# A last block's gathers put in order of halves of 64 tokens, and the second network of its first half run beside the third block

## What was changed

The last block's experts are gathered for its first 64 tokens and then for its last 64, each gather with 64 tokens and two experts of each. Its sums go into 256 columns of eight array tiles of TensorE. The first half is treated as a block of its own (number 4) in the second network: it shares the weight tiles of block 2 from tick 18 of the last 49 on, except for q, k and v, for which block 2 has had its tiles before. The second half (number 5) passes through the network after the last gather. A product for 64 tokens is made as two of 256 columns, one in each half of the output's partitions. The choice of experts takes six ticks per head instead of eight from tick 142 on. The outputs of block 2 and of the first half are stored at the end, just before those of the second half.

The diff, cut to its core:

```diff
-POST = [(0, 1), (2,), (3,)]
+HALVES = (NB, NB + 1)
+POST = [(0, 1), (2, HALVES[0]), (HALVES[1],)]
...
+LATE = 49
+FIRST_HALF = 17
+def late_rows(g):
+    b, h = g
+    rows = [[] for _ in range(LATE)]
+    def put(r, *steps):
+        rows[r] += steps
+    at = {(b, u): 6 + 2 * u for u in range(n_units(b))}
+    at.update({(h, u): FIRST_HALF + 7 + 2 * u for u in range(n_units(h))})
+    end = at[h, n_units(h) - 1]
+    for (k, u), r in at.items():
+        put(r + 6 - (r == end), ("zv", k, u))
+    for (k, u), r in at.items():
+        put(r + 4, ("zt", k, u))
+    t = FIRST_HALF + 1
+    put(t + 1, ("hx", h))
+    put(t + 2, ("qt", h))
+    put(t + 4, ("kt", h))
+    put(t + 14, ("yb", b), ("yb", h))
+    put(t + 17, ("yo", b))
+    put(t + 19, ("yo", h))
+    put(t + 26, ("mt", b), ("mt", h))
+    for k, u in at:
+        put(at[k, u] + 2, ("ze", k, u))
+    for k, u in at:
+        put(at[k, u] + 1, ("zd", k, u))
+    put(FIRST_HALF, ("ldhalf",), ("hu", h))
+    put(t + 12, ("sg", b))
+    put(t + 13, ("sg", h))
+    for k, u in at:
+        put(at[k, u], ("zs", k, u))
+    put(t + 8, ("ln", b))
+    put(t + 9, ("l2", b), ("ln", h))
+    put(t + 10, ("l2", h))
+    put(t + 15, ("ya", b))
+    put(t + 18, ("ya", h))
+    for i, pair in enumerate(pairs_of(tiles("q2", (b,)) + tiles("k2", (b,)) + tiles("v2", (b,)))):
+        put(i, *pair)
+    own = tiles("q2r", (h,)) + tiles("k2r", (h,)) + tiles("v2", (h,))
+    both = [s for name in ("vb", "ub", "zb", "za") for s in tiles(name, g)]
+    for gate, up in (("gb", "ud"), ("ga", "ua")):
+        for c in range(2):
+            both += tiles(gate, g, c) + [(up, g, c, i) for i in range(2)]
+    for i, pair in enumerate(pairs_of(own + both)):
+        put(t + i, *pair)
+    for i, pair in enumerate(pairs_of(tiles("wo", g, 0) + tiles("wo", g, 1))):
+        put(t + 27 + i, *pair)
+    return rows
...
-        row = {4: [("fin", b - 1)], 5: [("fd", b - 1), ("store", b - 1)]}.get(n, [])
+    fill += [[("ud", g, 0, i) for i in range(2)], [], [("ud", g, 1, 0)], [("ud", g, 1, 1)]]
+    between = {0: ("hx", b), 1: ("ln", b), 2: ("l2", b), 3: ("sg", b), 4: ("yb", b)}
+    k, h = POST[1]
+    more = {3: [("fin", k)], 4: [("fd", k), ("fin", h)], 5: [("fd", h)]}
+    for n in range(n_units(b) + 3):
+        row = []
         for lag, names in ((3, ("zv",)), (2, ("zt",)), (1, ("zd", "ze"))):
-            if 0 <= n - lag < n_units:
+            if 0 <= n - lag < n_units(b):
                 row += [(name, b, n - lag) for name in names]
         if n in between:
             row.append(between[n])
-        if n < n_units:
-            row += [("zp", b, n // 2)] * (n % 2 == 0) + [("zl", b, n)]
-        rows.append(row + fill[n])
+        if n < n_units(b):
+            row.append(("zs", b, n))
+        rows.append(row + more.get(n, []) + [s for k in fill[2 * n:2 * n + 2] for s in k])
     rows += [[("ya", b)], [("yo", b)]] + [[("ua", g, c, i) for i in range(2)] for c in range(2)]
     for h in range(2):
         rows += [[("mh", b, h)]] + [[("wo", g, c, 2 * h + i) for i in range(2)] for c in range(2)]
-    return rows + [[("fl", b)]]
+    return rows + [[("store", k) for k in POST[1]], [("fl", b)]]
...
+DENSE = PER_HEAD * 17 + 6
+def chosen_part(k):
+    if k < DENSE:
+        return k // PER_HEAD + LEAD, k % PER_HEAD
+    return 17 + LEAD + 1 + (k - DENSE) // 6, (k - DENSE) % 6
...
-    spread(second_rows((2,)), 3 * PER_BLOCK + 15, n, ticks)
+    for k, row in enumerate(late_rows(POST[1])):
+        ticks[n - LATE + k] += row
...
-        g = k // PER_HEAD + LEAD
-        if g < HEADS and k % PER_HEAD < 6:
-            out.append(("tk", g // HP, g % HP, k % PER_HEAD))
+        g, part = chosen_part(k)
+        if g < HEADS and part < 6:
...
+        def gather_column(n):
+            if n < GATHERS - SLOTS:
+                return n % (2 * SLOTS)
+            n -= GATHERS - SLOTS
+            return SLOTS * ((NB - 1) % 2) + TOP * (n % (SLOTS // 2) // PER_HEAD) + TG * (n % PER_HEAD) + n // (SLOTS // 2)
...
+            def product(ps, b, rows_, w, start, stop):
+                if b not in HALVES:
+                    return mm(ps[:, :], rows_, w, start, stop)
+                for q in range(2):
+                    last = mm(ps[side(q), 0:H], rows_, w[:, H * q:H * (q + 1)], start, stop)
+                return last
...
+                if b == NB - 1:
+                    m, final = k // (PER_BLOCK // 2) % 2, (k + 1) % (PER_BLOCK // 2) == 0
+                    if k % (PER_BLOCK // 2) == 0:
+                        for q in range(4):
+                            for r in range(2):
+                                mm(psum_y[r][quarter(q), H * m:H * (m + 1)], ident[:, quarter(2 * m + r)], h1[:, b, H * q:H * (q + 1)],
+                                   True, False)
+                    pe.wait_ge(mix_ready, k + 1)
+                    for i in range(BATCH):
+                        n = BATCH * k + i
+                        for q in range(4):
+                            for r in range(2):
+                                last = mm(psum_y[r][quarter(q), H * m:H * (m + 1)], mix_w[k % 2][side(r), i, :],
+                                          uv_rows[side(r), n % RING, D + H * q:D + H * (q + 1)], False, final and i == BATCH - 1)
+                    last.then_inc(uv_free, BATCH)
+                    return
...
+            def half_scales(b):
+                m = half_index(b)
+                j = slice(m, m + 1)
+                if is_last((b,)):
+                    scratch = junk
+                else:
+                    scratch = sc_words
+                    act.wait_ge(idx_ready, HP * (NB - 1))
+                for q in range(4):
+                    last = fn(half_rows_at(scratch, b, q, 1), psum_y[1][quarter(q), H * m:H * (m + 1)], ACT.Copy)
+                last.then_inc(y_copied, 1)
+                act.wait_ge(y_copied, 2 * m + 2)
...
+            def fold(dst, src, ready):
+                step(V.tensor_copy(half_sw[side(0), 0, 0:src.shape[1]], src[side(1), :]))
+                step(V.tensor_copy(half_sw[side(1), 0, 0:src.shape[1]], src[side(0), :]))
+                last = V.tensor_tensor(dst, src, half_sw[:, 0, 0:src.shape[1]], ALU.add)
+                if ready:
+                    last.then_inc(ready, 1)
+                else:
+                    step(last)
+            def half_rows_up(b):
+                m = half_index(b)
                 dve.wait_ge(uv_free, gather_y(b))
+                if is_last((b,)):
+                    dve.wait_ge(ld_l, 16)
+                    dve.wait_ge(b_full, B_AT[("hu", HALVES[0])])
+                else:
+                    dve.wait_ge(ld_u, 32)
+                    dve.wait_ge(b_full, B_AT[("n3", 2)])
+                scratch = junk if is_last((b,)) else sc_words
+                for q in range(4):
+                    last = V.tensor_copy(half_rows_at(scratch, b, q, 0), psum_y[0][quarter(q), H * m:H * (m + 1)])
+                last.then_inc(y_copied, 1)
+                dve.wait_ge(y_copied, 2 * m + 2)
                 for c in range(2):
+                    r = cell(b, c)
+                    weights = uv_rows[r, (GATHERS - RING) % RING, W * c:W * (c + 1)] if is_last((b,)) else w1_half[r, :]
+                    V.tensor_tensor(an[r, 0:W], scratch[r, 0:W], weights, ALU.mult).then_inc(u_ready, 1)
+                ps = cut(bank()[:, :], 4, P)
+                for c in range(2):
+                    last = V.tensor_tensor(turned((b,))[:, 4 * c:4 * c + 4, :], ps[:, :, cell(b, c)],
+                                           normg2[:, 4 * c:4 * c + 4].unsqueeze(2).broadcast_to([P, 4, TOK]), ALU.mult)
+                emptied(last)
+                dve.wait_ge(sq_done, m + 1)
+                fold(half_tot[:, m, :], half_ss[:, m, :], ss_ready)
...
-                    pool.wait_ge(idx_ready, n // TOP + 1)
+                head = gather_column(n) // TOP + HP * (n // SLOTS // 2 * 2)
+                if n % PER_HEAD == 0:
+                    pool.wait_ge(idx_ready, head + 1)
                 if n >= RING:
                     pool.wait_ge(uv_free, -(-(n - RING + 1) // BATCH) * BATCH)
```

More of the change, by code:

```diff
@@ L1 @@
+import itertools
 import math
@@ L22 @@
 W = 512
+H = W // 2
 HA, DH = 4, 64
@@ L64, with rows_of, first_row, width @@
 ROWS_2 = {"q2r": 0, "k2r": 1, "v2": 2, "za": 3, "ub": 4, "vb": 5, "zb": 6}
-def heads_per_unit(b):
-    return max(1, 4 // (b + 1)) if b != 2 else 1
+def rows_of(b):
+    return TOK if b in HALVES else P
+def first_row(b):
+    return P * (NB - 1) + TOK * (b - HALVES[0]) if b in HALVES else P * b
+def width(g):
+    return sum(rows_of(b) for b in g)
+def nth(b):
+    return b if b in HALVES else b + 1
+def end_row(b):
+    return first_row(b) + rows_of(b)
+def heads_per_unit(b):
+    return 4 // (b + 1)
+def n_units(b):
+    return H2 // 2 if b in HALVES else H2 // heads_per_unit(b)
+def unit_width(b):
+    return end_row(b) * (1 if b in HALVES else heads_per_unit(b))
 def unit_heads(b, u):
@@ L77, in units2 @@
 def units2(g):
```

(260 more changed lines are left out.)

431 lines of the change are left out of this document (223 added, 208 removed).

## The computation

```python
# first network, its last part: each token chooses 8 heads x 16 experts out of 128 x 128
u = u_table[experts]
hid = gelu(einsum('nkd,nd->nk', u, xb)) * gates
h = h + einsum('nk,nkd->nd', hid, v_table[experts])
x = rmsnorm(h, final_norm_w)
# second network
proj = rmsnorm_2(x, norm_g) @ w_in        # q k v z_a u_b v_b z_b: 512 columns each; g_a g_b: 1024 each
y_a = stick_breaking_attention(q, k, v) * silu(z_a)         # causal, over all earlier tokens, 8 heads of 64
y_b = spatial_gating(gelu(u_b), gelu(v_b), ...) * silu(z_b) # mixes tokens within 128, chunks of 64 causal
merged = sigmoid(g_a) * (y_a @ w_up_a) + sigmoid(g_b) * (y_b @ w_up_b)
out = rmsnorm_2(x + merged @ w_out, final_norm_g)
```

## Where the time went without the edit

| what | value |
|---|---|
| median of three runs | 1939.88 us (1939.05 to 1944.24) |
| the profiled execution's own time | 1942.81 us, span 1941.0 us |
| busy TensorE matmul, VectorE, ScalarE, GpSimd | 1504.6, 1325.4, 664.0, 608.9 us |
| DMA | 729.28 MB, 376 GB/s over the span |
| chain that ended last | TensorE 36%, DMA 29%, VectorE 22% |
| last sum of gathered rows ends (timeline) | 1801.14 us from the span's start |

### Its profile

How to read it: one execution, slowest core, us unless ns; L and a number is a source line. 1 busy time by engine, 2 the same in 40 slices (tenths; PEclk the granted TensorE clock), 3 DMA queues, 4 the chain that set the end, 5 groups by cost and what they waited for, 6 DMA issues and landing times.

```text
span 1941.0 us, 23897 instructions
## 1 busy us (share of the span) xinstructions
PE 1504.6 (78%) x8598; PEld 759.7 (39%) x8598; DVE 1325.4 (68%) x3538; ACT 664.0 (34%) x1236; POOL 608.9 (31%) x529
## 2 busy tenths in 40 slices
PE   7986777667788876777378978788985768767998
PEld 7565443225354433234045424332333223222453
DVE  4347777865789897875876578876766569744242
ACT  3223424333344255232241233521221245311472
POOL 1003323433243343433433333342333334422000
PEclk9988997679898988789589997679987985699999
DMA  6549999999998998999999999999999999999863
GB/s 227 178 139 412 416 417 418 420 417 417 396 416 344 396 417 337 388 419 416 421 410 410 418 418 405 361 404 418 419 417 370 417 418 406 421 417 413 321 233 121
DMA packets 128853, 729.28 MB, mean 376 GB/s; under 512 B 14688, under 2 KB 15872, under 8 KB 63200
## 3 DMA queue, kind: packets, MB, share of 16 engines
q0 software_dynamic: 74272, 537.80, 67.7%
q1 hardware_dynamic: 54464, 189.97, 25.6%
HBM read 725.61 MB, written 2.10 MB: 375 GB/s over the span
## 4 chain that ended last, share of the span: by engine, by line
PE 36%; DMA 29%; DVE 22%; issue 6%; ACT 5%; POOL 1%; SPq 0%; DVEq 0%; POOLq 0%; ACTq 0%
PE pa L928 20%; DMA uv_rows<-in_peer_uv,small 18%; DMA wbuf<-in_wt 11%; PE pb L928 9%; DVE uv_rows L2055 8%; PE py L928 7%; ACT area L1380 2%; ACT L1374 2%; POOL uv_rows L2301 1%; DVE tk L2064 1%; DVE tk L2065 1%; DVE area L2154 1%; ACT small L1380 1%; DVE small L2042 1%; DVE tk L2005 1%
## 5 line engine op out<-in xcount | busy, mean ns | idle before, releaser
L2301 POOL DMA_INDIRECT uv_rows<-in_peer_uv,small x512 | 601.5, 1175 | 1164.4 <-PE py L928 946.2
L2055 DVE CUSTOM_DVE_ANT_0 uv_rows<-uv_rows,xrep 128x1024 f32<-128x1024 f32 x512 | 615.0, 1223 | 205.4 <-DMA uv_rows<-in_peer_uv,small 200.2
L928 PE MATMUL py<-uv_rows,tk 64*32 64x512 f32 x4096 | 354.1, 755 | 278.4 <-DVE tk L2065 275.8
L928 PE MATMUL pa<-wbuf,area 128*128 128x512 f32 (+2 forms) x784 | 349.4, 596 | 46.0 <-DMA wbuf<-in_wt 43.2
L1380 ACT ACTIVATE small<-small 128x2 f32<-128x2 f32 (+4 forms) x327 | 70.3, 216 | 864.0 <-DVE small L2055 833.3
L1374 ACT ACT_TABLE_LOAD x250 | 320.8, 1283 | 5.4 <-DVE small L2187 1.0
L928 PE MATMUL pa<-area,wbuf 128*128 128x256 f32 (+2 forms) x1280 | 241.0, 348 | 21.8 <-issue 11.9
L928 PEld LDWEIGHTS pa<-area,wbuf 128*128 128x128 f32 x1280 | 206.7, 203 | 80.8 <-issue 43.9
L928 PEld LDWEIGHTS pa<-wbuf,area 128*128 128x128 f32 (+1 forms) x784 | 136.8, 192 | 258.0 <-issue 180.0
L928 PEld LDWEIGHTS py<-uv_rows,tk 64*32 64x32 f32 x4096 | 50.8, 115 | 426.3 <-DVE tk L2065 375.3
L928 PE MATMUL pb<-wbuf,area 128*128 128x512 f32 x304 | 152.6, 648 | 22.5 <-DMA wbuf<-in_wt 17.6
(11 more groups left out here) (255 smaller groups left out, 1233.1 us busy)
## 6 DMA issues: line engine op xcount, KB each, us to landing
wbuf<-in_wt SPq DMA_DIRECT2D x300, 512.0 KB
uv_rows<-in_wt SPq DMA_DIRECT2D x36, 512.0 KB, 5.5
uv_rows<-in_peer_uv,small POOLq DMA_INDIRECT x512
wbuf<-in_skT SPq DMA_DIRECT2D x11, 256.0 KB
h<-in_x SPq DMA_DIRECT2D x4, 512.0 KB
an<-in_x SPq DMA_DIRECT2D x3, 512.0 KB
out<-h SPq DMA_DIRECT2D x3, 512.0 KB, 8.3
area<-in_finw SPq DMA_DIRECT2D x2, 512.0 KB, 8.8
```

The costliest lines, as they stand in the source:

```text
L928: return nc.tensor.matmul(o, l, r, start=start, stop=stop, skip_group_check=True)
L2055: last = V.tensor_tensor_reduce(uv_rows[:, n % RING, 0:D], uv_rows[:, n % RING, 0:D], xrep[:, b % 2, n % TG, :], 1.0, 0.0, ALU.mult, ALU.a ...
L2301: nc.gpsimd.indirect_dma_start(uv_rows[:, n % RING, :], None, t["peer_uv"], bass.IndirectOffsetOnAxis(ap=expert_ids[:, c:c + 1].bitcast(U3 ...
```

## A guess before measuring

The prediction took the DMA to bound the kernel until the last gather, and loads instead of TensorE to bound the end after the change: 1939.9 - 56 + 15 + 5 = 1904 us, between 1890 and 1925 us.

## Measured

New time over old: 0.9964, so close to no change.

The changed kernel takes 1933.45 us (median of 16 runs) against 1940.26 us of the kernel before (16 runs): ratio 0.9964, 95% interval 0.9955 to 0.9972. The forecast was 1904 us, with a range from 1890 to 1925 us. The profiled execution has a span of 1934.7 us.

A forecast was written before the change was run, and what follows sets the result against it.

The forecast's parts named there:

- 56 us of gain behind the last gather: After the last sum of gathered rows: halving the tokens shortens the end from 140 to about 84 us, a gain of 56 us.
- 20 us of cost ahead of it: Ahead of the last sum: 15 us for 12 more tiles and perhaps 5 us of new waits.
- 5 us forecast for waits: Last 31 ticks, two tiles each for 192 tokens: the stage should stay DMA's, with perhaps 5 us of new waits.
- The step that failed: Last 31 ticks: two tiles take 5.3 us of TensorE besides sums and attention, a tick 6.5 us, against 7.5 us of DMA.
- The step that held: Ahead of the end: 12 more q, k and v tiles in a stage that the DMA bounds cost 15 us.
- The end: After the last sum: loads end about 70 us later, last products add about 7 us, norm and store 6 to 7 us.
- The other side: Last 31 ticks: clock stays at 0.66, a tick's TensorE work becomes 9.8 us, total about 1975 us; slower had chance 0.06.

## Looking back

### Why the prediction was wrong

The forecast was 56 us of gain behind the last gather and 20 us of cost ahead of it. Measured were 46.6 us of gain (139.9 to 93.3 us) and 40.3 us of cost (the last sum ends at 1841.4 instead of 1801.1 us). Of the 29 us by which the change fell short of the forecast, about 20 lie ahead of the last gather and 9 behind it.

**The main cause.** The change takes work from an end that TensorE bounds and puts it into ticks that looked to have room, TensorE having been busy 110 of 150 us there and having waited 27.7 us for weights. They had little: with the first half's products in them TensorE itself is the bound. In the last 24 ticks it is busy for 179.8 of 185.4 us at granted clock 1.00 and waits 1.1 us for weights, while the DMA's rate drops from 413 to 383 GB/s. With half the bytes of the 48 shared tiles left out this stretch took 184.2 us, practically the same. With a quarter of the first half's columns it took 174.1 us, the loads ran at 409 GB/s again, and the whole kernel was about 10.5 us faster, at 1922.48 us. The DMA engines' busy share was still 0.97 in the changed kernel, so the share alone does not name the bound; leaving out bytes, then columns, does.

**How much of the cost it explains.** From tick 200 to the last sum the changed kernel took 39 us longer. It moved 157.6 MB there instead of 150.1, 18 us at the 418 GB/s of full stretches, against 15 us forecast for the new tiles. The other 21 us, against 5 us forecast for waits, are lost rate. The last 24 ticks hold 13 of them: their 71.0 MB would have taken 172 us at the 413 GB/s of the kernel before, and the run with fewer columns got 11 us back. The remaining 8 us lie in ticks 200 to 231, where the rate was 393 and 385 instead of 404 and 407 GB/s; no run tried this loss, and its cause stays open. The trace shows one new wait there, 7.5 us of TensorE for VectorE at the change from the first half's sums to the second's.

**The step that failed.** The forecast held that a tick's TensorE work was 6.5 us against 7.5 us of DMA, so that the stage would stay the DMA's with 5 us of new waits. Three terms of a tick, from the trace:

- Two shared tiles take 5.86 us, not 5.3. Apart, a tile takes 1.75 us for 128 tokens and 0.88 us for 64, together 5.26 us for two. The rest is lost where products of the two widths follow each other. With all 128-token products of a pair ahead of the 64-token ones, so two changes of width per pair instead of four, a pair took 5.51 us: 0.18 us for each change saved. (The whole kernel gained nothing clear by it, as 6.5 us of waits for weights came in.) The Trainium skill, TensorEngine Tiling (Array Packing), section Tiling Modes, says that changing the tiling mode drains TensorE; this trace fits that, with the 0.18 us.
- A tick's sums take 1.02 us until the next product starts, 1.09 us until their last ends; in the kernel before it was 1.09 us too. The new sums are of 256 columns instead of 512, but there are 32 records per tick instead of 16, so the columns are the same. The forecast left about 1.2 us for sums, attention and turns (transposes on TensorE) together.
- Attention and turns add 18 us in the stretch, about 0.75 us per tick; of the forecast's 1.2 us the sums leave 0.2 us for them.

TensorE's 179.8 us over 24 ticks are 7.5 us per tick, equal to what was forecast for the DMA and above the 7.1 us that the 71.0 MB need at 418 GB/s. The 185.4 us are 5.6 us above TensorE's busy time; most of these are waits for VectorE and ScalarE.

**The step that held: own tiles.** Twelve more tiles for the first half's q, k and v were put at 15 us, by their bytes. With seven eighths of these bytes left out the kernel was about 11 us faster, at 1920.05 us (13.2 us by bytes at 418 GB/s), and the eight ticks that hold their products took 48.7 instead of 60.2 us. In those ticks of the changed kernel the granted clock is 0.78 and TensorE is busy for 42 of 60 us: there the bytes set the time. The forecast took all of the last 31 ticks for shared pairs; 24 hold one, six hold the first half's own tiles, and one holds none.

**The end.** The halving itself worked as forecast: a tile costs 0.88 us for 64 tokens, and the loads seem to bound the stage, at a DMA share of 1.02, until 62 us after the last sum. The forecast put this end at 84 us, and it took 93.3. The last weight load was issued 74 us after the last sum, where the loads were to be over by 70: near 62 us the load queue waited 6.1 us for TensorE to free a buffer, TensorE having waited 2.7 us for ScalarE, and the DMA share is 0.55 from there on. The last product then ends 84 us after the last sum, and norm and stores take 9 us instead of the 6 to 7 assumed (5.8 in the kernel before). That part is read from the trace; no run tried it.

**The other side.** The strongest risk named was a granted clock that stays at 0.66 in the shared ticks, with 1975 us. It did not come: with TensorE filled the clock was 1.00 there, where before it was 0.84. TensorE became the bound at full clock.

### What to carry to other kernels

Idle time of an engine in a stage is room only up to the other engine's bound: when work moves in, add up its time per step with all that the step holds (changes of shape, sums, turns), and compare it with the other bound before calling the stage the DMA's. When two bounds come close, removing one uncovers the other at once: here 27.5 us of TensorE's work removed gave 11 us. And a long transfer in the chain of waits is not a wait of that length: look at how long the engine that needed the data really waited (here 11.86 us of load in the chain, and 1.1 us of waits for weights in the whole stretch).

### What the runs showed of the hardware

- A change between 128-wide and 64-wide fp32 products costs TensorE about 0.18 us (a pair of weight tiles took 5.86 us with four changes and 5.51 us with two). That is a tenth of a 128-token tile; two changes fewer are 8 us over 24 pairs.
- Two 64-wide products in the two halves of the array run fully beside each other: 0.88 us per tile against 1.75 us for one of full width.
- The DMA engines' busy share fell less than their rate: with half of each shared tile's bytes left out the rate went from 383 to 319 GB/s and the share from 0.97 to 0.87.
